# Later modulation sums and separate rows for the branch gates in an eight-core encoder block

### Which function is being tuned?

```python
mod = c @ ada_w + ada_b                       # 6 sections of 1024, the same for every token
shift_mix, scale_mix, gate_mix, shift_mlp, scale_mlp, gate_mlp = split(mod, 6)
h = rms_norm(x, norm_mix_g) * (1 + scale_mix) + shift_mix
da_q, da_k, da_v, sw_q, sw_k, sw_v, ssm_z, ssm_xbc, ssm_dt, gate_logits = split(h @ w_in)
o_a, o_b, o_c = differential_attention(...), sliding_window_attention(...), mamba2_ssd(...)
g_a, g_b, g_c = split(sigmoid(gate_logits), 3)
merged = g_a * (o_a @ w_a) + g_b * (o_b @ w_b) + g_c * (o_c @ w_c)
x = x + gate_mix * (merged @ w_out)
h = rms_norm(x, norm_mlp_g) * (1 + scale_mlp) + shift_mlp
x = x + gate_mlp * (square(relu(h @ w_mlp1)) @ w_mlp2)
out = rms_norm(x, final_norm_g)
```

### Which lines change?

The gates of the three branches, which shared ring buffers 1 to 3 with the pieces, get 3 rows of 1024 of their own; the room for them comes from a smaller dynamic DMA scratch. The pieces are no longer all summed by the end of `conv9`: 20 of the 32 are, and the other twelve are summed two at a time after `q`, `k0`, `gate_c0`, `k1`, `gate_c1` and `k2` in VectorE's list, with the last `ada_rest` behind `gate_b0`. The columns of `mod` move to another part of the same PSUM bank, since the scores of the state-space branch use the old place meanwhile; the wait for `mod_rest` goes from ahead of `gate_c0` to behind `k3`.

```diff
-ADA_AFTER = {"conv1": 4, "conv2": 3, "conv3": 4, "conv4": 3, "conv5": 4, "conv6": 3, "conv7": 3, "C": 2, "conv8": 3, "conv9": 3}
+ADA_AFTER = {"conv1": 3, "conv2": 2, "conv3": 2, "conv4": 2, "conv5": 2, "conv6": 2, "conv7": 2, "C": 1, "conv8": 2, "conv9": 2,
+             "q": 2, "k0": 2, "gate_c0": 2, "k1": 2, "gate_c1": 2, "k2": 2}
...
+        gates = sb("gates", [P, 3, T])
-        branch_gate = {"c": ring[:, 1], "b": ring[:, 2], "a": ring[:, 3]}
+        branch_gate = {"c": gates[:, 0], "b": gates[:, 1], "a": gates[:, 2]}
...
-        mix_columns = ms[:, MODS:MODS + 2 * KT]
+        mix_columns = ms[:, 3 * P:3 * P + 2 * KT]
+        mod_columns = ms[:, 2 * P:2 * P + MODS]
...
             columns_job("conv2", whole, None, second_half)
-            ada_rest(0)
             turn(0)
...
             columns_job("conv4", whole)
-            ada_rest(1)
+            ada_rest(0)
             turn(3)
             state(0)
             columns_job("conv5", whole)
-            ada_rest(2)
...
             columns_job("conv6", whole)
-            ada_rest(3)
+            ada_rest(1)
             state(3)
             columns_job("conv7", whole)
-            ada_rest(4)
...
             columns_job("conv8", whole)
-            ada_rest(5)
+            ada_rest(2)
             state(5)
             columns_job("conv9", whole)
-            ada_rest(6)
+            ada_rest(3)
...
-            ada_rest(7)
             rows_job("q", own_tokens)
             state(7)
+            ada_rest(4)
...
-            pe.wait_ge(S["mod_rest"], 1)
...
             columns_job("k1", whole)
+            pe.wait_ge(S["m_ready"], GROUPS)
+            ada_rest(5)
...
             columns_job("k2", whole)
+            ada_rest(6)
...
             rows_job("gate_b0", own_tokens)
+            ada_rest(7)
             columns_job("k3", whole)
+            pe.wait_ge(S["mod_rest"], 1)
             sw_scores(0)
...
-            act.wait_ge(S["ada_cols"], len(ADA_SUMS))
             gate("c", 0)
...
             mask_sums(0)
             lo_to("q")
             mask_sums(1)
+            ada_after("q")
             lo_to("k0")
             weigh_decays(0)
             weigh_decays(1)
+            ada_after("k0")
+            lo_to("gate_c0")
+            ada_after("gate_c0")
             lo_to("k1")
             gather_y(0)
+            ada_after("k1")
             lo_to("k2")
             gather_y(1)
+            ada_after("gate_c1")
             lo_to("gate_b0")
+            ada_after("k2")
+
+            dve.wait_ge(S["ada_cols"], len(ADA_SUMS))
+            tt(mod[:, 2 * KT:MODS], mod_columns[:, 2 * KT:MODS], ...)
...
-    nc = bacc.Bacc("TRN2", target_bir_lowering=False, num_devices=CORES)
+    nc = bacc.Bacc("TRN2", target_bir_lowering=False, num_devices=CORES, dynamic_dma_scratch_size=1024)
```

More of the change, by code:

```diff
@@ L430, in ada_rest @@
                 at = section * KT + half * 4
-                ada_columns(n, ms[:, at:at + 4])
+                ada_columns(n, mod_columns[:, at:at + 4])
             def mix_rows(j):
@@ L1480, in _ @@
                         ALU.mult))
[L1482 to L1486, removed]
             def mask_sums(g):
@@ L1520, in _ @@
             weigh_decays(1)
+            ada_after("k0")
+            lo_to("gate_c0")
+            ada_after("gate_c0")
             lo_to("k1")
             gather_y(0)
+            ada_after("k1")
             lo_to("k2")
             gather_y(1)
+            ada_after("gate_c1")
             lo_to("gate_b0")
+            ada_after("k2")
+            dve.wait_ge(S["ada_cols"], len(ADA_SUMS))
+            tt(mod[:, 2 * KT:MODS], mod_columns[:, 2 * KT:MODS], par[:, C_ADAB + 2 * KT:C_ADAB + MODS], ALU.add
+               ).then_inc(S["mod_rest"], 1)
+            dve.wait_ge(S["mod_rest"], 1)
+            own.mark(stt(out=a_mlp[:], in0=mod[:, 32:40], scalar=1.0, in1=par[:, C_GMLP:C_GMLP + 8], op0=ALU.add, op1=ALU.mult))
             dve.wait_ge(S["y_root"], 1)
```

### What did one profiled run look like?

The page is one execution under the profiler, slowest core; times in us unless marked ns, Lnnn a source line. Parts: engine busy times, 40 slices in busy tenths (PEclk is TensorE's granted clock), DMA queues, the critical chain, the costliest instruction groups (busy, mean ns, idle before and its releaser), DMA issues.

```text
span 595.9 us, 7084 instructions; the slowest of 8 cores (586.8 to 595.9 us)
## 1 busy us (share of the span) xinstructions
PE 515.3 (86%) x2738; PEld 420.7 (71%) x2738; DVE 407.6 (68%) x420; ACT 287.3 (48%) x374; POOL 196.9 (33%) x77
## 2 busy tenths in 40 slices
PE   0579959989989999499999999996967878888985
PEld 0557748868778988388888888775856657767764
DVE  3465668775886988924354535479379769999985
ACT  4432342352412316164436457365845578677763
POOL 0000241163351436610223013013474426446543
PEclk9979979989999999699999999998979979999999
DMA  7994282607584464512555116265588767789970
GB/s 245 326 309 140 81 252 94 254 29 273 187 284 148 170 213 139 178 45 97 177 176 175 38 35 224 72 241 215 150 281 306 261 206 269 263 299 316 312 258 35
DMA packets 32145, 115.79 MB, mean 194 GB/s; under 512 B 3568, under 2 KB 4080, under 8 KB 31984
## 3 DMA queue, kind: packets, MB, share of 16 engines
q1 hardware_dynamic: 31104, 111.93, 55.9%
q10 hardware_dynamic: 1008, 3.41, 1.8%
HBM read 114.80 MB, written 0.52 MB: 194 GB/s over the span
## 4 chain that ended last, share of the span: by engine, by line
PE 59%; DVE 25%; DMA 6%; ACT 5%; issue 4%; SPq 1%; POOL 0%; ACTq 0%; DVEq 0%
PE acc L397 21%; PE acc L416 16%; DVE w_lo L1251 9%; PE acc L730 7%; DVE ring L1298 3%; DMA raw<-w_stream 3%; DVE ring L1301 2%; ACT w_hi L884 2%; DMA area<-x_t 2%; DVE area L1370 2%; PE st L763 1%; PE st L440 1%; DMA ring<-ada_pieces 1%; DVE ring L1732 1%; PE st L713 1%
## 5 line engine op out<-in xcount | busy, mean ns | idle before, releaser
L364 POOL TENSOR_TENSOR w_lo<-raw,w_hi 128x1024 fp32r<-128x1024 f32 x54 | 143.9, 2676 | 347.3 <-ACT w_hi L884 347.3
L884 ACT ACTIVATE w_hi<-raw 128x1024 fp32r<-128x1024 f32 x100 | 104.1, 1059 | 75.7 <-PE acc L416 32.7
L416 PE MATMUL acc<-w_hi,h_hi 128*128 128x512 f32 x256 | 107.4, 419 | 18.6 <-DVE w_lo L1251 7.1
L416 PE MATMUL acc<-w_hi,h_lo 128*128 128x512 f32 x256 | 102.9, 402 | 0.0
L416 PE MATMUL acc<-w_lo,h_hi 128*128 128x512 f32 x256 | 102.7, 401 | 0.0
L1251 DVE TENSOR_TENSOR w_lo<-raw,w_hi 128x1024 fp32r<-128x1024 f32 x46 | 72.5, 1598 | 22.4 <-ACT w_hi L884 22.1
L397 PE MATMUL acc<-h_hi,w_hi 128*128 128x512 f32 (+1 forms) x240 | 79.0, 406 | 8.2 <-DVE area L1370 6.4
L397 PE MATMUL acc<-h_lo,w_hi 128*128 128x512 f32 (+1 forms) x240 | 76.3, 394 | 0.0
L397 PE MATMUL acc<-h_hi,w_lo 128*128 128x512 f32 (+1 forms) x240 | 75.7, 392 | 0.0
L416 PEld LDWEIGHTS acc<-w_hi,h_hi 128*128 128x128 f32 x256 | 50.3, 196 | 34.7 <-issue 11.3
L397 PEld LDWEIGHTS acc<-h_hi,w_hi 128*128 128x128 f32 x240 | 45.4, 198 | 17.9 <-DVE area L1370 6.9
(11 more groups left out here) (280 smaller groups left out, 745.2 us busy)
## 6 DMA issues: line engine op xcount, KB each, us to landing
raw<-w_stream SPq DMA_DIRECT2D x100, 512.0 KB, 5.1
ring<-ada_pieces SPq DMA_DIRECT2D x32, 512.0 KB, 5.1
area<-w_stream SPq DMA_DIRECT2D x30, 512.0 KB, 5.9
maps<-w_stream SPq DMA_DIRECT2D x16, 512.0 KB, 5.7
area<-x_t SPq DMA_DIRECT2D x8, 512.0 KB, 10.0
ring<-mix_pieces SPq DMA_DIRECT2D x8, 512.0 KB, 14.2
swb<-w_stream SPq DMA_DIRECT2D x8, 512.0 KB, 6.5
raw<-mix_pieces SPq DMA_DIRECT2D x4, 512.0 KB, 14.6
```

Of the source, the lines that this page charges most:

```text
L364: pool.tensor_tensor(w_lo[:, n % SPLIT], raw_unit(n), w_hi[:, n % SPLIT].bitcast(F32), ALU.subtract).then_inc(S["lo_pool"], 1)
L416: mm = pe.matmul(result(name)[:, 0:HALF], tile_of(x, k), wt[:, n % SPLIT, w], start=i == 0 and kk == 0 and t == 0, stop=n == units[-1] and ...
L884: act.activation(w_hi[:, n % SPLIT], raw_unit(n), ACT.Copy).then_inc(S["hi_ready"], 1)
```

### What were the times without the change?

| | us |
|---|---|
| median of 3 timed runs (lowest, highest) | 597.87 (596.56, 598.74) |
| the profiled execution's own time | 597.85 |
| its span on the slowest core (fastest core) | 595.9 (586.8) |
| TensorE busy, share of the span | 515.3, 86% |
| VectorE busy | 407.6, 68% |
| ScalarE busy | 287.3, 48% |
| GpSimd busy | 196.9, 33% |
| chain that ended last: TensorE, VectorE, DMA, ScalarE | 59%, 25%, 6%, 5% |
| 240 to 250 us: TensorE busy, VectorE busy | 1.65, 9.83 |
| granted clock there, and from 250 to 260 us | 0.63, 0.69 |
| granted clock from 260 to 360 us | 1.00 |

### Did it help?

The edit cost 2.5% of the run time.

| | before | after |
|---|---|---|
| median of the timed runs, us | 597.21 | 612.56 |
| lowest, highest | 596.29, 598.74 | 610.52, 613.02 |
| ratio, 95% interval | | 1.0251 (1.0221 to 1.0281) |
| spans of the 8 cores, us | 586.8 to 595.9 | 600.5 to 610.9 |

What follows compares the result with a forecast made beforehand. TensorE was taken to set the pace where the change acts, except where its list waits for a sum of pieces. From 597.9 us, about 15 removed and about 19 added gave 602 us, range 594 to 608.

Steps and rivals of the forecast that it cites:

- the three places where TensorE would wait: TensorE's new waits: ahead of `k1` about 9 us, ahead of `k2` 1 to 2 us, behind `gate_b0` 4 to 5 us.
- the two later waits: Ahead of `k2` 1 to 2 us; behind `gate_b0` 4 to 5 us, with about 1 us of clock.
- What the change takes away: Ahead of `q`, wait and lower clock, about 11.5 us; shorter conv-job waits, 3 to 4 us; removed about 15 us.
- the 1 us that the prediction added for `q` on the other side: At `q`, now waiting for its splits: 1 us, counted among the about 19 us added.
- The wait ahead of `k1`: TensorE idles about 9 us because unit 35 is written near 292, not 282.1, and pays 2 us of lower clock.
- loads that land 8 us after unit 38 is issued: Two pieces of `k0` load behind unit 38, the last landing after about 8 us; VectorE waits before writing unit 35.
- The wait ahead of `k2`: The unit of `k2` follows two pieces in VectorE's list: 1 to 2 us.
- a piece that loads late: Ahead of `k2`, one of two pieces loads only after TensorE's own sum; part of the 1 to 2 us.
- The wait behind `gate_b0`: `ada_rest(7)` needs four more pieces, 6 us of VectorE after `gather_y(1)` and two units: 4 to 5 us, about 1 of clock.

### Why was the prediction wrong?

The direction was right, and so were the three places where TensorE would wait; the size was not: 602 us was forecast with a range of 594 to 608, and 612.6 was measured. The step that failed is the price of the two later waits, ahead of `k2` and behind `gate_b0`: they were put at 1 to 2 and about 5.5 us, and these stages grew by 7.5 and 11.7.

The main cause of the measured loss is that the later sums stand ahead of work that TensorE needs next, in lists that are worked off in order. It makes three new waits of TensorE, 7.8 us ahead of `k1`, 3.8 us ahead of `k2` and 7.9 us ahead of `k3`, each followed by matmuls at half clock. With the splits (`w_lo`) of `k1` and `k2` moved ahead of the pieces in VectorE's list the kernel took 598.7 us, with the last `ada_rest` moved behind `k3` in TensorE's 601.1 us, and with both 587.5 us, 1.7% less than before the change.

The stages are counted between four instructions of VectorE, `mask_sums(1)` (behind `k0`), `gather_y(0)` (behind `k1`), `gather_y(1)` (behind `k2`) and `sw_soften(0)` (behind `k3`), as medians over the eight cores; waits and durations are those of the slowest core, 6.

- **What the change takes away.** The prediction held it to be about 15 us: 11.5 for the wait of 8.4 us ahead of `q` with its lower clock, and 3 to 4 us of shorter waits in the convolution jobs. Up to `mask_sums(1)` the cores were 15.9 us earlier. The sum is right, its parts are less so. From the last matmul ahead of `q` to `mask_sums(1)` 10.1 us were won, inside of which is the 1 us that the prediction added for `q` on the other side. Up to that matmul it was 6.0 us; the waits fell there by only about 3 us (10.3 to 7.3, median), and three of the `ada_rest`, about 0.8 us each, had moved out of that stretch, a term that the prediction did not have on either side.
- **The wait ahead of `k1`.** Forecast: 9 us of wait and 2 of lower clock, 11 in all. Measured: 7.8 us of wait, 0.8 of moved products and 2.1 of lower clock; the stage grew by 10.8. The size was right, the weight of its causes not quite: the prediction let VectorE stand for loads that land 8 us after unit 38 is issued. They were there after about 6.7 us (269.99 less 263.30), and VectorE stood 2.9 us for them. With these loads issued earlier, TensorE still waited 5.8 us.
- **The wait ahead of `k2`, the first mis-sized term.** "1 to 2 us" was forecast, and the stage grew by 7.5. The prediction looked for the cause in a piece that loads late. VectorE never stood for that one. The wait of 3.8 us was VectorE's work alone: from the start of `gather_y(0)` to the end of unit 40's split it needed 9.1 us (289.55 to 298.65), while TensorE was through with `gate_c1` in 5.5. One of VectorE's operations took 2.67 us instead of 0.75, next to one of GpSimd; without these 1.9 us the wait comes to 1.9 (an estimate from these rows), as forecast. And the prediction priced neither the matmuls at half clock behind the wait, 2.9 us, nor the products that moved here, 0.8.
- **The wait behind `gate_b0`, the second one.** "4 to 5 us, with about 1 us of clock" was forecast, and the stage grew by 11.7. The list was read rightly and VectorE's time in it was put too short: from the start of `gather_y(1)` to the last piece 13.3 us went by, while TensorE needed only some 5.5 us for `gate_b0`, and the wait was 7.9 us. Of the 13.3 us, 4.5 were for two splits that took 2.35 before, again next to an operation of GpSimd; without these 2.1 us the wait comes to about 5.8 (estimate), still over the 4 to 5. Behind it the eight small products and the matmuls ran at half clock: the products took 1.9 us, 1.1 more than at full clock, and the matmuls 2.0 us more.
- **The rows.** That they cost nothing was assumed without a word. It held: with the rows, the smaller scratch and the dropped wait of ScalarE alone the kernel took 597.5 us, ratio 1.0001 (0.9983 to 1.0019).

In sum, 16 us were won where 15 were forecast, and 30 lost where 19 were forecast. Of the 11 us between, 6 are in `k2` and 6 in `k3`, less 1 for `q`. Over both, about 4 us of the 12 are the operations next to GpSimd's, 5 the clock beyond the 1 us forecast, 1.6 the moved products, and the rest waits priced too low from the durations that the rows did show. Neither the clock nor the neighbourhood of GpSimd was tried on its own; the 7.0 us of clock in the matmuls (2.1, 2.9 and 2.0) are read from the duration of the 48 matmuls of each job, and the collisions from the durations of single operations.

The operations that lie next to each other (timelines of after on core 6, first GpSimd's):

```profile
293.52 2.65 POOL L367 TENSOR_TENSOR w_lo<-raw,w_hi 128x1024 fp32r<-128x1024 f32 x1 [13.11 <-ACT w_hi L888]
...
321.46 2.65 POOL L367 TENSOR_TENSOR w_lo<-raw,w_hi 128x1024 fp32r<-128x1024 f32 x1 [4.45 <-ACT w_hi L888]
```

```profile
293.19 0.75 DVE L1304 SCALAR_TENSOR_TENSOR ring<-ring,par 128x512 f32<-128x512 f32 x1
294.04 2.67 DVE L1301 SCALAR_TENSOR_TENSOR ring<-ring,par 128x512 f32<-128x512 f32 x1
296.75 0.75 DVE L1304 SCALAR_TENSOR_TENSOR ring<-ring,par 128x512 f32<-128x512 f32 x1
...
321.82 4.51 DVE L1254 TENSOR_TENSOR w_lo<-raw,w_hi 128x1024 fp32r<-128x1024 f32 x2
```

GpSimd's first ends at 296.17 us and VectorE's beside it 0.54 us later, nearly as if its 0.75 us of work had begun only then. The Trainium skill, page "SBUF — State Buffer", section "Who interferes with whom", calls the port pair that VectorE shares with GpSimd "an exclusive lock", so that one of two such operations is held up until the other is through; the trace agrees, with 0.54 us from the end of the one to the end of the other. The two splits that begin within GpSimd's second operation take 4.5 us together.

### What carries over to other kernels?

Background work that is moved into a later stretch must stand behind everything in its engine's list that the pacing engine needs next; the slack of the stretch is not enough. The same goes for what consumes it: if its result is needed only later, as that of the last `ada_rest` here, it stands behind the next large job. Here the same pieces cost 15 us as the change placed them. With the splits ahead of them alone the kernel was about level with before (598.7 us, ratio 1.0018), and with the last `ada_rest` behind `k3` too it was 10 us faster. When such a wait is priced, add up the whole list of the slower engine from the last common event, with its operations next to GpSimd's at their long duration (here 2.67 us for 0.75), and add what the matmuls behind each wait lose at the lower clock (here 2 to 3 us) and the consumer's own products (0.8 us).

### What was not expected of the hardware?

The clock also fell after a short wait. With the splits of `k1` and `k2` moved ahead of the pieces, TensorE waited only 1.4 us behind `k1`, and behind this wait stood small products (the eight of one column of `ada_rest`, then 16 of 64 columns each). The stretches of that kernel on core 0 (us of each stretch, busy us of PE, PEld, DVE, ACT, POOL, then the granted clock, DMA share, GB/s):

```profile
274.00:276.00 2.00, 0.58 (x3) 0.16 (x2) 1.74 (x3) 1.38 (x2) 0.00 (x0) 1.00 0.57 102
276.00:278.00 2.00, 1.97 (x16) 2.00 (x17) 0.56 (x2) 0.59 (x1) 0.00 (x0) 0.90 1.00 383
278.00:280.00 2.00, 2.00 (x11) 2.00 (x11) 1.86 (x3) 0.00 (x0) 0.00 (x0) 0.50 1.04 397
```

From 278 us on the granted clock is 0.50, and the 16 products take 2.88 us and the two of the state 1.81, where they took 1.73 and 0.91 before. With the wait of 1.4 us and the eight products of `ada_rest`, 1.0 us, that is the 4.5 us by which this stage, `gate_c0` and `k1`, stayed above the 20.4 us of before. The `ada_rest` takes 0.8 us without a wait too, so the wait of 1.4 us comes to 3.7 in all, over two and a half times its length. In the kernel with the change as it was, the same products stood behind `k1` without a wait between: the clock stayed at 1.00, and the 16 took 1.84 us and the two 0.93. With the wait, the two took 1.53 to 1.82 us on all eight cores, but the 16 took 2.7 to 2.9 on only five and 1.84 on the other three, where the clock fell a little later. That the wait brings the clock down there is read from this comparison; the wait alone was not taken away.
